# Stick values computed feature by feature, scores on 64 rows, routing with held weights

**Profile.** How to read it: one execution, slowest core, us unless ns; L and a number is a source line. 1 busy time by engine, 2 the same in 40 slices (tenths; PEclk the granted TensorE clock), 3 DMA queues, 4 the chain that set the end, 5 groups by cost and what they waited for, 6 DMA issues and landing times.

```text
span 1540.1 us, 17844 instructions
## 1 busy us (share of the span) xinstructions
PE 1466.3 (95%) x6955; PEld 776.1 (50%) x6959; DVE 566.0 (37%) x861; ACT 160.9 (10%) x308; POOL 73.4 (5%) x85
## 2 busy tenths in 40 slices
PE   5899999999999999999999999999999999999994
PEld 3678886788554473444444433434434434434331
DVE  4663656666762461222222222222222212212246
ACT  1001201133320040000000000000000000000000
POOL 6900000000000000000000000000000000000000
PEclk9999999999999989999999999999999999999996
DMA  9999779669777568999999999999999999999993
GB/s 394 412 401 395 305 283 386 240 254 391 295 273 307 218 273 357 384 413 422 422 422 422 422 422 422 422 422 422 422 422 422 422 422 422 422 422 422 422 422 120
DMA packets 81306, 576.10 MB, mean 374 GB/s; under 512 B 10226, under 2 KB 10610, under 8 KB 11378
## 3 DMA queue, kind: packets, MB, share of 16 engines
q1 hardware_dynamic: 78480, 568.36, 90.1%
q10 hardware_dynamic: 2788, 7.21, 1.2%
HBM read 573.18 MB, written 2.10 MB: 374 GB/s over the span
## 4 chain that ended last, share of the span: by engine, by line
PE 77%; DMA 15%; DVE 3%; ACT 1%; issue 0%; SPq 0%; POOL 0%; DVEq 0%
PE ps L1447 24%; DMA ring<-in_w_down 14%; PE ps L1010 11%; PE ps L1473 8%; PE ps L1421 8%; PE ps L1321 7%; PE ps L1412 6%; PE ps L1036 4%; PE ps L1156 1%; PE ps L1134 1%; PE ps L1029 1%; PE ps L1211 1%; DMA ring<-in_w_mod 1%; PE ps L1145 1%; PE ps L1019 0%; PE ps L1338 0%
## 5 line engine op out<-in xcount | busy, mean ns | idle before, releaser
L1447 PE MATMUL ps<-ring,keyval 128*64 128x512 f32 x1384 | 383.6, 594 | 0.0
L1447 PEld LDWEIGHTS ps<-ring,keyval 128*64 128x64 f32 x1384 | 120.1, 137 | 200.7 <-issue 197.0
L1010 PE MATMUL ps<-featT,ring 128*128 128x256 f32 x928 | 215.8, 388 | 5.3 <-DVE featT L1570 3.5
L1473 PE MATMUL ps<-ring,work 128*64 128x512 f32 x640 | 174.7, 604 | 22.8 <-DMA ring<-in_w_down 22.8
L2059 DVE TENSOR_SCALAR keyval<-ps,cols 128x128 f32<-128x128 f32 x256 | 87.5, 404 | 295.1 <-PE ps L1421 295.1
L1010 PEld LDWEIGHTS ps<-featT,ring 128*128 128x128 f32 x928 | 177.8, 195 | 31.0 <-issue 4.7
L2038 DVE TENSOR_TENSOR featT<-featT,ps 128x512 f32<-128x512 f32 x112 | 75.6, 685 | 208.8 <-PE ps L1412 208.8
L1421 PEld LDWEIGHTS ps<-work,queryT 128*128 128x128 f32 x1024 | 122.8, 192 | 36.8 <-issue 36.8
L1421 PE MATMUL ps<-work,queryT 128*128 128x128 f32 x1024 | 126.3, 277 | 1.4 <-DVE work L2047 1.4
L1412 PE MATMUL ps<-keyval,work 128*128 128x512 f32 x240 | 120.0, 612 | 0.0
L1447 PE MATMUL ps<-bias,keyval 128*64 128x512 f32 x264 | 116.9, 595 | 0.0
(11 more groups left out here) (304 smaller groups left out, 1243.7 us busy)
## 6 DMA issues: line engine op xcount, KB each, us to landing
ring<-in_w_gate SPq DMA_DIRECT2D x92, 1024.0 KB, 20.8
ring<-in_w_up SPq DMA_DIRECT2D x81, 1024.0 KB, 21.4
ring<-in_w_down SPq DMA_DIRECT2D x80, 1024.0 KB, 19.3
ring<-in_w_ada SPq DMA_DIRECT2D x64, 1024.0 KB, 7.4
ring<-in_w_in SPq DMA_DIRECT2D x40, 1024.0 KB, 9.9
ring<-in_w_mod SPq DMA_DIRECT2D x32, 1024.0 KB, 13.7
bias<-in_w_down SPq DMA_DIRECT2D x31, 1024.0 KB, 18.5
g1b<-in_w_up SPq DMA_DIRECT2D x30, 1024.0 KB, 22.9
```

What stands on the lines that cost most here:

```text
L1010: return mm(ps[:, b, half * SEQ:(half + 1) * SEQ], lhsT, featT[:, k, :], start=first and half == 0, stop=final, skip_group_check=True)
L1447: last = mm(ps[e * WIN:(e + 1) * WIN, m, :], x_pair[:, k, e * WIN:(e + 1) * WIN], slots[pair_slot(j + e, first)][:, kk * BN:(kk + 1) * BN] ...
L1473: last = mm(ps[e * WIN:(e + 1) * WIN, 2 + n, :], hidT[:, k * P + e * WIN:k * P + (e + 1) * WIN], slots[pair_slot(j + e, first)][:, n * BN: ...
```

**Starting point.**

- median of 3 runs: 1541.56 us (1540.85 to 1541.98)
- profiled execution, its own time: 1542.09 us
- its span: 1540.1 us
- PE busy: 1466.3 us (95%)
- VectorE (DVE) busy: 566.0 us
- ScalarE (ACT) busy: 160.9 us
- DMA: 576.10 MB, mean 374 GB/s
- DMA, 650 to 1540 us: 98% busy, 409 GB/s
- PE in the stick values (L1231, L1233, L1235), 32 instructions each: 6.0, 6.2 and 6.2 us
- PE in the transposes of C and A/B (L1243): 3.9 us, 32 instructions
- chain of waits, router's products of block 1 (L1338), 32 instructions: 1.75, 1.55 and 3.27 us
- chain of waits, block 1's LayerNorm: DVE and GpSimd (POOL), 548.8 to 554.9 us
- chain of waits, after the router's logits: ACT queryT 4.38 us, ACT g2b 1.80 us, to 572.14 us

**Reference program.**

```python
# stick breaking, group C (strictly causal)
z = jnp.einsum('bqhd,bkhd->bhqk', qi, k).astype(jnp.float32) * SCALE
log_1mb = jnp.where(mask, jax.nn.log_sigmoid(-z), 0.0)
tail = lax.cumsum(log_1mb, axis=3, reverse=True) - log_1mb
a = jnp.where(mask, jnp.exp(jax.nn.log_sigmoid(z) + tail), 0.0)
o_c = jnp.einsum('bhqk,bkhd->bqhd', a, vf)
# softmax of A and B
s = jnp.einsum('bqgrd,bkgd->bgrqk', qi, ki).astype(jnp.float32) * SCALE
# norm of each group, output projection
merged = jnp.concatenate([group_rms(o_a), group_rms(o_b), group_rms(o_c)], axis=-1) * mix_gain
y = merged @ w_out
# routing
g_sel = jnp.argmax(pg, axis=-1)
le_sel = jnp.take_along_axis(le, g_sel[:, None, None], axis=1)[:, 0]
pe = jax.nn.softmax(le_sel.astype(jnp.float32), axis=-1)
top_p, top_e = lax.top_k(pe, TOP_K)
# experts
hid = jax.nn.silu(xblk @ w_gate[e]) * (xblk @ w_up[e])
out = hid @ w_down[e]
```

**Modification.** The stick values are computed transposed: the values are the held operand (64 columns) and the weights of the sticks stream, an even head to output partitions 0 to 63 and an odd one to 64 to 127. So group C needs no transposes ahead of w_out. ACT squares the transposed result, DVE adds the squares, PE sums them over the partitions with ones, GpSimd takes the power of 128x256 elements, and DVE scales each of the eight tiles as the projection comes to it. The softmax scores are taken on the 64 rows that hold data, with the head batches regrouped so that two heads of one batch lie in the upper and two in the lower rows. In the router the weights (128x36) are held and the features stream, even slices to partitions 0 to 35, odd ones to 64 to 99; a copy and a second product fold the two parts. The gate row sums (ones by g2b) are split in two halves, the first ahead of block 1's transposes, and the first pair waits for them later. The two best experts are found by comparing all pairs. Cut to its core:

```diff
         acc_row = {3: bias[:, 0:BN], 4: queryT[:, 0, 0:2, :].rearrange("p k t -> p (k t)")}
+        sticksT = [tokens[:, b // 2, 1024 + b % 2 * 512:1024 + (b % 2 + 1) * 512] for b in range(4)]
+        squared_sticks = [work[:, at:at + 512] for at in (3072 + 512, 3072 + 1024, 3072 + 1024, 3072)]
...
-                part = ssq[:, :, lo:hi]
-                power = minus_half[:, 0:TB * (hi - lo)].rearrange("p (c g) -> p c g", c=TB)
-                g.tensor_tensor(part, part, power, ALU.pow).then_inc(rstd_ready, 1)
+                power = minus_half[:, 0:wide] if wide <= TB * 3 else minus_half[:, 0:1].broadcast_to([P, wide])
+                g.tensor_tensor(value, value, power, ALU.pow).then_inc(rstd_ready, 1)
...
+            def square_sticks(b):
+
+                act.wait_ge(small_taken, small_turn("sticks", b, 0) + 1)
+                if b == 2:
+                    act.wait_ge(c_squares, 1)
+                square(squared_sticks[b], sticksT[b])
...
-                    squares_c(a - 1)
-            for b in (1, 3):
-                act.wait_ge(c_turned, b + 1)
-                for k in (8 + 2 * b, 9 + 2 * b):
-                    sc.mul(featT[:, k, :], ps[:, b, (k % 2) * SEQ:(k % 2 + 1) * SEQ],
-                           gaincol[:, k:k + 1]).then_inc(c_odd, 1)
-
-            act.wait_ge(c_turned, 4)
...
+            for half, bank in ((0, 4), (1, 2)):
+                act.wait_ge(g2_sum, half + 1)
+                sc.activation(g2b[:, half * 2 * BN:(half + 1) * 2 * BN], psf[:, bank * BN:(bank + 2) * BN], ACT.Identity,
+                              bias=1.0).then_inc(g2_taken, 1)
...
-                              start=True, stop=True)
-                last.then_inc(s_done, 1)
+
+                def operands(i):
+
+                    g = i // 2
+                    rows = slice(g * HD, (g + 1) * HD)
+                    return queryT[rows, g, tiles + 2 * (b % 2) + i % 2, :], keyT[rows, ktile, :]
+
+                def last_queries(i):
+
+                    q, k = operands(i)
+                    return mm(psf[:, i * 256:(i + 1) * 256], q[:, P:2 * P], k, start=True, stop=True)
+
+                def first_queries(i):
+
+                    q, k = operands(i)
+                    return mm(psf[:, 2 * BN + i * P:2 * BN + (i + 1) * P], q[:, 0:P], k[:, 0:P], start=True, stop=True)
+
+                first_queries(2)
+                last_queries(0)
+                first_queries(3).then_inc(upper_keys, 1)
+                last_queries(1)
+                last_queries(2)
+                pe.wait_ge(upper_keys, b + 1)
+                first_queries(0)
+                last_queries(3).then_inc(s_done, 1)
+                first_queries(1).then_inc(s_done, 1)
 
...
                     small_bank("sticks", b, 0)
                 else:
                     pe.wait_ge(clamp_done, 3)
-                for i in range(4):
+
+                def weigh_first(i):
+
                     v0, at = V_C + (4 * b + i) * HD, STICK_AT[i]
-                    mm(ps[:, bank, i * HD:(i + 1) * HD], s[:, at * 256:at * 256 + P], value[:, 0, v0:v0 + HD],
-                       start=True, stop=True)
-                    mm(ps[:, bank, 256 + i * HD:256 + (i + 1) * HD], s[:, at * 256 + P:(at + 1) * 256],
-                       value[:, 0, v0:v0 + HD], start=True, stop=False)
-                    last = mm(ps[:, bank, 256 + i * HD:256 + (i + 1) * HD], s[:, 1024 + at * P:1024 + (at + 1) * P],
-                              value[:, 1, v0:v0 + HD], start=False, stop=True)
+                    mm(ps[i % 2 * HD:(i % 2 + 1) * HD, bank, i // 2 * SEQ:(i // 2 + 1) * SEQ], value[:, 0, v0:v0 + HD],
+                       s[:, at * 256:(at + 1) * 256], start=True, stop=False)
+
+                def weigh_last(i):
+
+                    v0, at = V_C + (4 * b + i) * HD, STICK_AT[i]
+                    return mm(ps[i % 2 * HD:(i % 2 + 1) * HD, bank, i // 2 * SEQ + P:(i // 2 + 1) * SEQ],
+                              value[:, 1, v0:v0 + HD], s[:, 1024 + at * P:1024 + (at + 1) * P], start=False, stop=True)
+
+                for i in (0, 2):
+                    weigh_first(i)
+                    weigh_first(i + 1)
+                    weigh_last(i)
+                    last = weigh_last(i + 1)
                 last.then_inc(oc_full, 1)
 
...
             def route(c, n):
 
                 pe.wait_ge(x1T_copied, 4 * c + n + 1)
+                if n == 0:
+                    mm(ps[:, c, 0:P], ident[:], gbw_wide[:, :, 24:32], start=True, stop=False, skip_group_check=True)
                 for k in range(4 * n, 4 * n + 4):
-                    last = mm(ps[:, c, 0:NG + NE], featT[:, k, c * P:(c + 1) * P], wr[:, k, :],
-                              start=k == 0, stop=k == KC - 1)
+                    at = k % 2 * 64
+                    last = mm(ps[at:at + NG + NE, c, 0:P], wr[:, k, :], featT[:, k, c * P:(c + 1) * P],
+                              start=False, stop=k >= KC - 2, skip_group_check=True)
                 return last
+
+            def fold_parts(c):
+
+                pe.wait_ge(part_taken, c + 1)
+                mm(ps[:, c, 384:384 + NG + NE], route_parts[0:PARTS, c, :], two_parts[0:PARTS, :],
+                   start=True, stop=True).then_inc(folded, 1)
+
+            def gate_row_sums(half):
+
+                for n in (0, 1):
+                    f = slice((2 * half + n) * BN, (2 * half + n + 1) * BN)
+                    last = mm(ps[:, (4, 2)[half] + n, :], ones[:], g2b[:, f], start=True, stop=True)
+                last.then_inc(g2_sum, 1)
 
...
-                    for t in range(4):
-                        turn_merged(4 + t, t).then_inc(c_turned, 1)
                 for j in range(4):
                     out_product(1, j, k)
-            pe.wait_ge(c_even, 4)
-            pe.wait_ge(c_odd, 4)
+                if k == 0:
+                    pe.wait_ge(c_squares, 3)
+                    for t in (0, 1):
+                        last = mm(ps[:, NORM_BANK, 0:SEQ], ones[:], squared_sticks[0][:, t * SEQ:(t + 1) * SEQ],
+                                  start=t == 0, stop=t == 1)
+                    last.then_inc(c_norm, 1)
+            pe.wait_ge(ada_taken, 2)
+            pe.wait_ge(var_ready, NORMS_C)
             for k in range(AHEAD):
                 for j in range(4):
                     last = out_product(0, j, k)
                 last.then_inc(pe_freed, 1)
             for k in range(AHEAD, KC - HELD):
                 arrived(pe, index_of("wout", k, 0))
+                if k >= KC // 2:
+                    pe.wait_ge(c_ready, k - KC // 2 + 1)
                 for c in range(TB):
                     for j in range(4):
                         last = out_product(c, j, k)
...
                     for k in range(KC - HELD, KC):
                         if (c, j) == (0, 0):
                             arrived(pe, index_of("wout", k, 0))
+                            pe.wait_ge(c_ready, 8)
                         last = out_product(c, j, k)
                         if (c, j) == (1, 3):
...
-            mm(ps[:, 0, 64:64 + NG + NE], neg_ones[:], wsum[:, 0, :], start=True, stop=True)
-            mm(ps[:, 0, 128:128 + NG + NE], ones[:], wsum[:, 1, :], start=True, stop=True).then_inc(route_const, 1)
+            mm(ps[:, 0, 192:192 + NG + NE], neg_ones[:], wsum[:, 0, :], start=True, stop=True)
+            mm(ps[:, 0, 256:256 + NG + NE], ones[:], wsum[:, 1, :], start=True, stop=True).then_inc(route_mm, 1)
+            pe.wait_ge(dve_freed, ada_done(5))
+            pe.wait_ge(y_taken, 4 * TB)
+            gate_row_sums(0)
             turn_rows(1, 0)
             turn_rows(1, 1)
+            fold_parts(0)
             route(1, 0)
             turn_rows(1, 2)
             route(1, 1)
             turn_rows(1, 3)
             route(1, 2)
             route(1, 3).then_inc(route_mm, 1)
-            pe.wait_ge(dve_freed, ada_done(5))
-            pe.wait_ge(y_taken, 4 * TB)
-            for n in range(4):
-                last = mm(ps[:, 4 + n, :], ones[:], g2b[:, n * BN:(n + 1) * BN], start=True, stop=True)
-            last.then_inc(g2_sum, 1)
...
                 dve.wait_ge(oc_full, b + 1)
-                dve.tensor_copy(merged[:, :, 1024 + b * 256:1024 + (b + 1) * 256],
-                                ps[:, (SMALL, SMALL, 0, 1)[b], :].rearrange("p (c n) -> p c n", c=TB)).then_inc(small_taken, 1)
+                dve.tensor_copy(sticksT[b], ps[:, (SMALL, SMALL, 0, 1)[b], :]).then_inc(small_taken, 1)
+
+            def add_squares(b):
+
+                dve.wait_ge(sq_done, 2 * TB + b + 1)
+                if b > 1:
+                    dve.wait_ge(c_squares, b - 1)
+                dve.tensor_tensor(squared_sticks[0], squared_sticks[0], squared_sticks[b], ALU.add).then_inc(c_squares, 1)
 
...
+            dve.wait_ge(c_norm, 1)
+            dve.tensor_scalar(stick_norm, ps[:, NORM_BANK, 0:SEQ], 1.0 / 1024, 1e-6, ALU.mult, ALU.add).then_inc(var_ready, 1)
             deviation()
...
```

(145 more changed lines are left out.)

58 lines of the change are left out of this document (24 added, 34 removed).

**Outcome.** The edit cost 0.62% of the run time.

| | before | changed |
|---|---|---|
| median | 1541.77 us (1540.85 to 1543.66, 4 runs) | 1552.09 us (1548.09 to 1553.95, 4 runs) |
| profiled execution, its own time | 1542.09 us | 1548.09 us |
| its span | 1540.1 us | 1546.3 us |

The ratio of the times is 1.0062, 95% interval 1.0040 to 1.0084: the change made the kernel slower. The profiled execution of the changed kernel is the lowest of its four runs. The traces explain its 6 us; the other 4 us of the median stand in runs without a trace.

What follows compares the result with a forecast made beforehand. The prediction took TensorE's work to set the pace from 200 to 520 us, DMA behind it in the experts. Its terms summed to 22 us, less a quarter, giving 1525 us, 8 times in 10 between 1517 and 1535.

Steps and rivals of the forecast that it cites:

- The step that failed: Group C's norm: the GpSimd power over 128x256 is needed only at the ninth slice, some 50 us later, so hidden.
- The rival that was named: Stick chain ahead of the output projection: TensorE waits all it saved and some 3 us more, 1545 us; slower: 0.03.
- What bounds the stretch: From 200 to 520 us TensorE's own work sets the pace; gains reach the end about one for one.
- Scores: Softmax scores on 64 rows: a 256- and 128-column couple falls from 0.50 to 0.36 us; 6.7 us over 48 couples.
- Stick values: Stick value products: 96 instructions taking 18.4 us become 64, paired on both halves, taking 6 us; 12 us less.
- Group C's transposes and norm: Ahead of the output projection: 16 transposes go, half of 3.9 us; sums by ones give 0.9 back; 1 us gained.
- Router: Block 1's 32 instructions on the chain: half of their time goes, the fold costs 0.7 us; 2 to 3 us gained.
- The shorter choice of the two experts: In the router: brings nothing, because ScalarE's normed rows (4.38 us) and g2b still end last.
- The quarter taken off: Off the 22 us sum: TensorE will wait for ScalarE's and VectorE's chains, and DMA is near its limit in places.

**Why the prediction was wrong.**

I had forecast 1525 us (1517 to 1535) and faster with a chance of 0.92; measured were 1552.09 us against 1541.77.

**The cause.** The changed kernel takes the norm of group C as a power over 128x256 elements on GpSimd, and that one instruction lasts 41.1 us. VectorE waits for it (41.3 us), and in VectorE's program the sums over modulation weights stand behind the wait. They hold ring slots, SyncE issues its loads in order and stood 40.6 us at a load of w_out, and TensorE, after six slices, waited 18.4 us for data. Its granted clock was 0.85 around that wait, and the output projection took 132.35 us, against 110.84 us with the power on ScalarE: 21.5 us more, of which 18.4 are the wait. With the power on ScalarE (two activations of 0.42 us) and all else of the change kept, the kernel took 1523.30 us, 0.9865 of before (0.9836 to 0.9894). With the power left on GpSimd and only four of the sums moved ahead of the wait it took 1528.88 us, 0.9903 (0.9872 to 0.9934). With the power and the wait alone added to the old kernel it took 1556.30 us, 1.0089 (1.0054 to 1.0123), and TensorE waited 10.2 us for w_out.

**The step that failed**: "The power over 128x256 on GpSimd is needed only at the ninth slice, some 50 us later, so it is hidden." Its literal claim holds: the scaled tiles stood at 471 to 474 us, and without the starvation TensorE would have come to the ninth slice some 56 us after w_out's start at 425.0 us (8 x 6.87 us, and 0.9 us for the sums by ones), at about 481 us. But I had followed the result of the power only to the engine that uses it last. I had not followed the queue of the engine that waits for it: what else is in it, and which resources those instructions release. Nor had I priced the power, which stood at nothing in the sum, though the trace of before has powers of three widths on GpSimd:

```profile
L649 POOL TENSOR_TENSOR ssq<-ssq,minus_half x2: 707/1852/2998, 387.2 to 436.1; 128x4 f32<-128x4 f32 x1, 128x2 f32<-128x2 f32 x1
```

```profile
L584 POOL TENSOR_TENSOR rstd<-rstd,minus_half x8: 537/554/2587, 9.9 to 1526.7; 128x1 f32<-128x1 f32 x8
```

These give the shortest, median and longest in ns: 0.55 us for one column as the median and 0.71 us for two, so 0.15 us a column and an estimate of 0.4 + 256 x 0.15 = 39 us, where 41.1 was measured. The same rows hold slower ones, 2.59 us for one column and 3.00 for four, so the estimate could have been doubted, but none of them allows a price near nothing. The rest could have been worked out too: TensorE has six slices of w_out, 6.87 us each or about 41 us, before it needs the one whose load waits for a sum on VectorE.

**The rival that was named** (waits of TensorE inside the stick chain ahead of w_out, 1545 us) did not occur: w_out began 10.7 us earlier, and TensorE showed no new kind of wait before it. The side was that of the rival, the mechanism another.

**What bounds the stretch** held. TensorE sets the pace from 200 to 520 us, and a gain there comes through to the end about one for one: with the power on ScalarE, w_out began 12.8 us earlier (422.89 against 435.66 us), w_out took 110.84 instead of 113.15 us, LayerNorm and router 20.4 instead of 24.4 us, 19.1 us in all, and the profiled span fell by 18.7. The chain with the power on ScalarE:

```profile
422.89 3.54 PE ps L1369 x8
...
427.30 106.43 PE ps L1369 x248
533.73 1.92 PE ps L1378 x16
...
554.17 5.52 PE ps L1490 x32
```

and the place in the kernel before that answers to its last line:

```profile
573.25 3.81 PE ps L1421 x32
```

**The terms.** The sum of 22 us, less a quarter (16.5 us), was near those 19.1 us, but by luck in several places:

- Scores, forecast 6.7 us, came to 7.2. In the chain one batch takes 2.82 us before (229.50 to 232.32) and 1.51 after (228.32 to 229.83); the six batches gained 1.1 to 1.3 us each. The size was right, the prices were not: a 256-column and a 128-column instruction together cost 0.35 us before and 0.19 after, where the forecast had 0.50 and 0.36. Both prices were too high by about the same amount.
- Stick values, forecast 12 us, came to 5.1. Two batches last 5.31 us before and 2.75 after. The chain of before:

```profile
432.95 0.22 PE ps L1235 x2
433.18 0.22 PE ps L1231 x2
433.40 0.22 PE ps L1233 x2
433.62 0.22 PE ps L1235 x2
433.85 1.81 PE ps L984 x8
```

and of the changed kernel:

```profile
420.28 0.58 PE ps L1265 x4
420.86 0.22 PE ps L1271 x4
421.08 0.43 PE ps L1265 x4
```

  One old instruction costs 0.11 us. I had divided the groups' busy time by their count and got 0.19 us. That rule, given ahead of the prediction for the pace of a group, does not hold here: three lines (L1231, L1233, L1235) that alternate on TensorE overlap, and the same microsecond is counted in each. It is also what made both prices of the scores too high. Eight new ones take 0.65 to 0.80 us, 0.09 us each by the two batches (2.75 us for 32), near the 0.1 us forecast. So 96 x 0.11 = 10.6 us became 64 x 0.086 = 5.5 us, where the forecast had 18.4 us become 6. Scores and stick values together, 12.3 us, stand against an earlier start of w_out by 10.7 us in the changed kernel, 12.4 with the sums moved ahead, 12.8 with the power on ScalarE. The 2.1 us between the first and the last stood already at 178 us, and up to there the two kernels do the same.
- Group C's transposes and norm, forecast 1 us: w_out became 2.3 us shorter. The 1.9 us of transposes that went and the 0.9 us of sums by ones that came give 1.0 of it, as forecast. The other 1.3 is the clock of the traced run of the old kernel: its first seven instructions of w_out took 4.50 us, 0.64 us each, where the pace is 0.43, in this stretch (granted clock 0.67):

```profile
435.00:440.00 5.00, 5.00 (x11) 2.50 (x12) 1.83 (x5) 0.63 (x4) 0.71 (x1) 0.67 0.50 210
```

  With the long power added to the old kernel the clock there was 1.00 (437 to 442 us), so this part need not come from the change.
- Router, forecast 2 to 3 us, gave 4.0 us, and by the estimate below nearly all of it goes with the clock. I had priced the old products from those of block 1, 0.20 us each, without looking at the clock they ran at. The old kernel from 550 to 554 and from 554 to 566 us (granted clock third from the end), and its products of block 0:

```profile
550.00:554.00 4.00, 4.00 (x38) 4.00 (x38) 3.60 (x5) 1.33 (x3) 2.48 (x1) 1.00 1.01 422
554.00:566.00 12.00, 11.81 (x55) 11.02 (x55) 6.90 (x18) 2.38 (x5) 0.64 (x2) 0.52 0.59 251
```

```profile
550.53 3.66 PE L1338 MATMUL ps<-wr,featT 128*128 128x36 f32 x32
```

  and the new products of block 0, at a granted clock of 1.00:

```profile
559.42 1.94 PE L1383 MATMUL ps<-featT,wr 128*36 128x128 f32 x32
```

  At full clock an old instruction costs 0.11 us and a new one 0.06. The stretch that became shorter is that of block 1's transposes, products and, in the new form, the fold: 10.35 us before (554.94 to 565.29), 6.3 after (563.73 to 570.04). The 16 instructions of transposes in it, the same in both, took 3.8 us before and 2.6 after, by the clock alone. At full clock the old form would have taken about 2.6 + 3.7 = 6.3 us, an estimate from these rows, so on this chain the new form itself brought about nothing. The low clock stood there in both traces of the old form (0.52 again from 568 to 580 us with the long power added) and in none of the three of the new one; why was not tested.
- The shorter choice of the two experts brought nothing on the chain, as forecast: ScalarE's four rows (4.37 us) and g2b (1.75 us) still end last.

**The quarter taken off** for new waits, 5.5 us, was too much; almost none appeared. That error, the stick values counted 7 us too high and some 3 us that the clock added to the gain in w_out and the router beyond their forecasts largely cancelled.

**What to carry to other kernels.**

When an instruction gets longer or moves to another engine, it isn't enough to ask when its result is needed. Go down the in-order queue of whoever waits for it, list what each later instruction releases (ring slots above all), and compare the wait with what the consumer holds in stock; here 41 us of wait stood against 42 us of stock (six slices and the sums by ones), plus sums and a load before the next slice could land. Put what frees slots ahead of the wait, or do the step elsewhere: Exp(-0.5 Ln(x)) on ScalarE took 0.87 us. And for a group of instructions that alternates with others take its cost from the chain or from start to start, not from busy time by count, and look at the granted clock of the rows from which a price is taken.

**What the runs showed of the hardware.**

A power on GpSimd costs by the element of a partition: 0.55 us (128x1), 0.71 us (128x2), 41.1 us (128x256; 43.2 us in the run with four sums of VectorE during it), about 0.16 us a column, and the same for ones as for real data. Some of the short ones took about 2 us more (2.59 us for 128x1, 3.00 us for 128x4), and no run shows why. VectorE's scaling of the same 128x256, two multiplications in one instruction, takes about 0.4 us (3.26 us for eight). The Trainium skill, "GPSIMD Engine Reference", section "4.1 Engine selection", puts GpSimd about twice as slow as VectorE for an elementwise add, multiply or maximum with two inputs; no run here has such a pair. The power measured here took some 100 times as long as VectorE's scaling, so that factor isn't to be carried over to a power.

VectorE does not step over a blocked instruction: three of its sums had their data (placed ahead of the wait they ran at once, from 428.06 us on, while the power was under way), yet behind the wait it started nothing between 429.43 and 471.10 us. The Trainium skill, "PSUM — Partial Sum Buffer", section "Engine vs sequencer instructions", says that "ScalarE/VectorE/GpSimdE queues are strict FIFO", and the trace agrees.

Starving TensorE costs more than the wait: around the 18.4 us its granted clock was 0.85 and 0.86 (450 to 480 and 480 to 520 us), and w_out lasted 21.5 us longer than without the starvation (132.35 against 110.84 us, with the power on ScalarE).

The same float32 product of 128x128 by 128x36 cost 0.11 us an instruction at a granted clock of 1.00 and 0.20 us at 0.50 (556 to 566 us), the lower of the two levels, 1.2 GHz.
